# Weight passes over two blocks at a time: longer rows of 512-column and of 256-column products

**Trace summary.** The page is one execution under the profiler, slowest core; times in us unless marked ns, Lnnn a source line. Parts: engine busy times, 40 slices in busy tenths (PEclk is TensorE's granted clock), DMA queues, the critical chain, the costliest instruction groups (busy, mean ns, idle before and its releaser), DMA issues.

```text
span 2192.0 us, 29512 instructions
## 1 busy us (share of the span) xinstructions
PE 2155.9 (98%) x11798; PEld 1867.7 (85%) x11798; DVE 1277.5 (58%) x1858; ACT 1103.2 (50%) x1526; POOL 403.3 (18%) x176
## 2 busy tenths in 40 slices
PE   8999999999999999999999999999999999999998
PEld 7888988888988898888888888788888888888886
DVE  5544448765566337755577666665555545555556
ACT  4444554554364555545455455546535534544543
POOL 0000333431000333442006875000000000000000
PEclk9999999999999999999999999999999999999999
DMA  8666555655666555565656655545666666666664
GB/s 279 195 180 187 161 148 162 174 164 180 187 185 189 157 157 156 177 173 165 192 164 203 190 173 173 174 145 163 192 194 190 191 192 193 189 193 193 187 193 140
DMA packets 324376, 394.66 MB, mean 180 GB/s; under 512 B 20320, under 2 KB 252384, under 8 KB 323472
## 3 DMA queue, kind: packets, MB, share of 16 engines
q1 hardware_dynamic: 322592, 383.20, 58.1%
q0 software_dynamic: 1648, 9.58, 1.2%
HBM read 390.63 MB, written 2.10 MB: 179 GB/s over the span
## 4 chain that ended last, share of the span: by engine, by line
PE 95%; DVE 2%; ACT 1%; issue 1%; DMA 1%; SPq 0%; DVEq 0%; ACTq 0%
PE acc L646 34%; PE acc L661 18%; PE acc L663 12%; PE acc L648 12%; PE acc L649 12%; PE obank L738 1%; PE tb L587 1%; PE tb L716 1%; PE sbank L706 1%; DVE low L477 1%; PE sbank L764 1%; ACT high L877 0%; PE obank L739 0%; PE sbank L705 0%; ACT x_nat L1062 0%
## 5 line engine op out<-in xcount | busy, mean ns | idle before, releaser
L877 ACT ACTIVATE high<-raw 128x1024 fp32r<-128x1024 f32 (+1 forms) x729 | 763.2, 1050 | 808.7 <-PE acc L646 208.2
L477 DVE TENSOR_TENSOR low<-raw,high 128x1024 fp32r<-128x1024 f32 (+1 forms) x569 | 705.6, 1241 | 635.1 <-ACT high L877 632.3
L646 PE MATMUL acc<-xhl,high 128*128 128x512 f32 x3200 | 772.8, 392 | 4.1 <-ACT cb L1168 2.2
L646 PEld LDWEIGHTS acc<-xhl,high 128*128 128x128 f32 x3200 | 587.5, 189 | 118.4 <-issue 2.8
L477 POOL TENSOR_TENSOR low<-raw,high 128x1024 fp32r<-128x1024 f32 x160 | 395.7, 2478 | 732.8 <-ACT high L877 732.6
L661 PE MATMUL acc<-xhl,low 128*128 128x256 f32 x3200 | 434.7, 286 | 2.7 <-DVE low L477 1.4
L661 PEld LDWEIGHTS acc<-xhl,low 128*128 128x128 f32 x3200 | 415.5, 191 | 19.1 <-DVE xhl L1663 1.7
L648 PE MATMUL acc<-high,yhl 128*128 128x512 f32 (+1 forms) x1044 | 383.7, 374 | 1.4 <-DVE work L1537 1.4
L649 PE MATMUL acc<-high,yhl 128*128 128x512 f32 (+1 forms) x1044 | 382.2, 372 | 0.0
L663 PE MATMUL acc<-low,yhl 128*128 128x512 f32 (+1 forms) x1044 | 244.8, 375 | 0.4 <-DVE yhl L1639 0.2
L648 PEld LDWEIGHTS acc<-high,yhl 128*128 128x128 f32 x1044 | 197.0, 189 | 36.4 <-DVE work L1537 1.8
(11 more groups left out here) (206 smaller groups left out, 1273.7 us busy)
## 6 DMA issues: line engine op xcount, KB each, us to landing
raw<-in_w_in SPq DMA_DIRECT2D x336, 512.0 KB, 3.7
raw<-in_w_ff SPq DMA_DIRECT2D x256, 512.0 KB, 4.2
raw<-in_w_out SPq DMA_DIRECT2D x91, 512.0 KB, 4.4
raw<-in_w_mem_kv SPq DMA_DIRECT2D x32, 512.0 KB, 4.8
raw<-in_w_out SPq DMA_DIRECT2D x10, 256.0 KB, 2.7
x_nat<-in_mem SPq DMA_DIRECT2D x4, 512.0 KB, 7.8
x_nat<-in_x POOLq DMA_DIRECT2D x4, 512.0 KB, 6.2
yf<-in_ln_gain POOLq DMA_DIRECT2D x2, 1024.0 KB, 4.9
```

What stands on the lines that cost most here:

```text
L477: eng.tensor_tensor(part(low, g), part(raw, g), part(high, g).bitcast(F32), ALU.subtract).then_inc(ready, 1)
L646: ins = pe.matmul(acc[:, 2 * (c.acc % 2) + s, :], wh[:, t, at], vhl, start=first, stop=last)
L877: act.activation(part(high, g), part(raw, g), ACT.Copy).then_inc(high_ready, 1)
```

**Starting point.**

- Time, median of 3 runs: 2194.28 us (2192.26 to 2195.25)
- Profiled execution: its own time: 2193.77 us
- Its span, first to last instruction: 2192.0 us
- Mean granted clock of PE: 0.996
- PE busy: 2155.9 us, 98% of the span
- ACT busy: 1103.2 us, 50%
- DVE busy: 1277.5 us, 58%
- POOL busy: 403.3 us, 18%
- H products (L646): 3328, 392 to 408 ns each
- L products (L661): 3328, 284 to 286 ns each

**Computes.**

```python
# twice: hybrid_layer
h = x @ w_in                      # 2048 x 8278: queries, keys, values, gates, indexer
y_fox = fox_attention(...)        # 6 heads, decay by a cumulated forget gate
y_dsa = dsa_attention(...)        # 6 heads, keys chosen by a top-64 of indexer scores
y_mem = memory_attention(...)     # 4 heads on 256 memory rows
x = layer_norm(ALPHA * x + concat(gated) @ w_out)
# once: second_block
proj = rms_norm(h) @ w_in_2       # queries, keys, values, and two halves of a gated unit
h += rms_norm(concat(moba_attention, conformer_conv) @ w_out_2)
h += rms_norm(square(relu(rms_norm(h) @ w_ff1)) @ w_ff2)
```

**Patch.** For all flipped chunks but `nar`, `mk`, and the two `f1` chunks that are interleaved, the passes go over two blocks at a time. With H and L and the number of the block in its chunk, a chunk's order before is H0 L0 | L1 H1 | H2 L2 | L3 H3, and now H0 H1 L0 | L1 | L2 L3 H2 | H3. The bars are the places where a block is counted as used and small work may follow. The transposes inside a block (`between`) now stand ahead of the last pass of that block: ahead of L0, L1, H2 or H3. The same products are made in both orders. 98 chunks are changed.

```diff
-                if c.blocks.index(g) % 2:
-                    with_low(False)
+                n = c.blocks.index(g)
+                end = n == len(c.blocks) - 1
+                if c.flipped and k[0] not in ("nar", "mk") and k not in (("f1", 0, 0), ("f1", 0, 1)):
+                    if n == 0:
+                        with_high(g, True, False)
+                        with_high(g + 1, False, False)
+                    if n == 2:
+                        with_low(g, False)
+                        with_low(g + 1, False)
                     if between:
                         prob_transposes(*between)
-                    ins = with_high(False, g == c.blocks[-1])
-                else:
-                    with_high(g == c.blocks[0], False)
+                    ins = with_high(g, False, end) if n >= 2 else with_low(g, False)
+                elif n % 2:
+                    with_low(g, False)
                     if between:
                         prob_transposes(*between)
-                    ins = with_low(g == c.blocks[-1])
+                    ins = with_high(g, False, end)
+                else:
+                    with_high(g, n == 0, False)
+                    if between:
+                        prob_transposes(*between)
+                    ins = with_low(g, end)
```

More of the change, by code:

```diff
@@ L630, in weight_block, with tiles_of, with_high @@
                 operands_ready(c, i)
-                wh, wl = part(high, g), part(low, g)
-                tiles = [(t, c.kt0 + c.nk * i + t, s) for t in range(c.nk) for s in rows[:len(outs)]]
-                def with_high(start, stop):
+                def tiles_of(g):
+                    i = chunk_at[g][1]
+                    return [(t, c.kt0 + c.nk * i + t, s) for t in range(c.nk) for s in rows[:len(outs)]]
+                def with_high(g, start, stop):
                     pe.wait_ge(high_ready, g + 1)
-                    for t, kt, s in tiles:
+                    wh = part(high, g)
+                    for t, kt, s in tiles_of(g):
                         first, last = start and t == 0, stop and t == c.nk - 1
@@ L650, in with_high, with with_low @@
                     return ins
-                def with_low(stop):
+                def with_low(g, stop):
                     low_taken(pe, g)
-                    for t, kt, s in tiles:
+                    wl = part(low, g)
+                    for t, kt, s in tiles_of(g):
                         last = stop and t == c.nk - 1
```

**Effect.** Run time stayed within half a per cent, up by 0.50%.

| | before | after |
|---|---|---|
| median of 5 runs each | 2194.28 us | 2204.69 us |
| lowest to highest | 2192.26 to 2195.72 | 2202.85 to 2207.46 |
| the profiled execution | 2193.77 us | 2204.69 us |
| its span, mean granted clock | 2192.0 us, 0.996 | 2202.9 us, 0.995 |

The ratio is 1.0050, with a 95% interval of 1.0039 to 1.0062: the kernel became 10.4 us slower. The forecast was 2204.8 us, by a sum of +10.5.

A forecast was written before the change was run, and what follows sets the result against it. PE's back-to-back order was taken to bound the kernel. -2.4 + 7.4 + 1.2 + 0.8 + 1.8 + 1.7 = +10.5 us on 2193.77 gave 2204.3, forecast as a median of 2204.8 us; range 2197 to 2210.

The forecast's parts named there:

- What bounds the kernel: PE's order, back to back, sets the time (95% of the chain); only product distance and PE's waits can change it.
- Row changes: Over 98 chunks, 96 fewer pairs of changes between H and L at 0.025 us each: 2.4 us less.
- b = 44 to 72: Small work at a third block: values wait for ACT's probability copy, 0.7 to 0.83 us each, 7.4 in two layers.
- b = 124: Small work at a third block, ACT idle ahead of its copy: priced at nothing, up to 0.7 us.
- b = 119: Transposes in a second block: ACT's copy waits for block 118's release; stall 0.6 us, 1.2 us in two layers.
- The second block: Second block of layers, b = 62, 70, 78: values wait for the copy, 0.25 us each taken, 0.8 in all.
- `val` 0: PE waits for DVE's low parts of b = 10 and 11, with 8 H no longer covering: 1.8 us more.
- The clock: Idle PE in `val` 0 brings one more fall of the granted clock to 0.50: 1.7 us, bounds nothing and 1.7.
- Only the rows count: Rival, chance 0.17: ACT and DVE catch up or slack is wider; 2191.9 us, or up to 2198.6 with some stalls.
- Long rows run faster: Rival, chance 0.03: products behind the sixteenth of a row come 11 ns sooner, 34 us gained; 2173 us with stalls.
- More waits than I count: Rival, chance 0.10: POOL's low parts, b = 124 and DVE's rotation add some 15 places at 0.4 us; 2211 us.
- the 66 us: Estimate by the skill page's product gap, if long rows alone reached it, over 98 chunks: 66 us less; not adopted.

The follow-up runs named there:

- e5: Order H L H L H L H L in the 65 chunks without attention work, the rest as in the kernel before: 2196.18 us, ratio 1.0012.
- e3: Changed kernel, but ACT copies the transposed probabilities ahead of a high part where transposes stand in a second or third block: 2196.56 us, ratio 1.0012.
- e4: Changed kernel, but the scores come right behind a chunk's first pass of 8 H: 2199.83 us, ratio 1.0031.
- e7: Changed kernel with a fill of 20 unread products of 256 columns in the second wait of `val` 0: 2204.26 us, ratio 1.0054.
- e8: The changed kernel run again without any edit: 2202.34 us, one run.
- e9: The changed kernel run once more without any edit: 2202.69 us, one run.
- e1_clean_only: New order only in the 65 flipped chunks without attention work and outside `val` 0, the rest as before: 2191.89 us, ratio 0.9992.

**Why the prediction came out right, point by point.**

- **What bounds the kernel.** Right: each wait that appeared on PE stands in the time in full. Beside the waits only PE's own pace counts: row changes, rows cut by small work, and the clock.
- **Row changes, -2.4 us.** Right in kind, a little too large: the price is 0.02 us a pair and not 0.025 (-0.02 in a clean chunk, +0.04 for two more pairs in `e5`), so 96 pairs are -1.9 us. The starts in a timeline are rounded to 0.01 us, which leaves this much open; the term was bounded between 1.5 and 3.5 us.
- **b = 44 to 72, 0.7 to 0.83 us each, 7.4 in two layers.** Right in its places and in its total: 0.66 to 0.84 each, 7.7 in two. Of each, 0.39 to 0.62 us is a wait (0.7 to 0.83 was forecast); the remainder is in good part what stays in `e3` without a wait (0.11 to 0.19), which the working did not have. So the waits came out smaller than priced, and a cost that was left out made up for it. The copy's start, put 1.83 us later, came 1.82 us later counted from the chunk's start (234.25 less 225.01 before, 235.96 less 224.90 after), and the allowance of 0.10 us from the copy's end to PE's start was 0.14 at b = 44, 0.11 at b = 72 and 0.10 at b = 119.
- **b = 124, nothing.** Missed by 0.2 us a layer, which is gone when the copy comes first (0.01 in `e3`); within its bounds.
- **b = 119, 0.6 us.** Right: 0.56 and 0.58, of it 0.51 us a wait, by the mechanism named, block 118 released too late; `e4` shows that the scores have no part in it.
- **The second block, 0.8 us.** 0.26, 0.26 and 0.27, 0.8 in all, the number forecast. But it was picked between bounds of nothing and 0.83 each without a working, so this is luck; 0.10 to 0.11 of each stays when the copy comes first.
- **A gain that the sum did not have.** In the kernel before, PE waited 0.16 us for the copy at b = 74, behind a broken row. The new order takes that wait away: -0.39 us in each layer. The working looked for waits that come and not for those that go.
- **`val` 0, +1.8 us.** Right: 1.81 and 1.82 where no fall comes there (`e3`, `e4`, `e7`, `e8`), and both waits in their place.
- **The clock, +1.7 us.** The mechanism was there, its size was taken too surely. A fall cost 1.6 us here in the profiled execution and 1.3 in `e9` (growth 3.13), but behind this wait it came in 2 of 5 executions only. The sum took one whole fall, the upper of the bounds that the step gave, where the runs point to 0.6 to 2.0 us on average.

The growths of the table already hold what each chunk saved by its rows, so they add up without a row term of their own: -1.2 - 0.3 + 7.7 + 1.1 + 0.4 - 0.8 + 0.8 + 1.8 - 0.25 = +9.3, and with the fall of the profiled execution, 1.6, +10.9, which is what its span grew by. Between the medians it is +10.4, which leaves 1.1 for the clock. The forecast had +8.8 without the clock and 1.7 for it. Term by term, without the clock: the gain at b = 74 (0.8) was missing and b = 119 was 0.1 too high; row changes were taken 0.6 to 0.7 too favourable (the 65 clean chunks give 1.75 of the 2.4, and the other chunks' savings are inside their growths), b = 124 by 0.4 and the places at b = 44 to 72 by 0.3. The clock was taken 0.6 too high. That these nearly cancel, and the forecast met the median within 0.1 us, is luck; that it came within a microsecond or two rests on the waits, which were where the working put them.

The rivals fell by one row each. "Only the rows count" needed the values at b = 44 without idle time. "Long rows run faster" needed fewer than 7.28 us for 32 H. "More waits than I count" needed some 6 us more at further places; of the places it names, b = 124 gave 0.4 us in two layers and the others nothing beyond the sum, so it fell too. The Trainium skill (TensorE: Matmul & The Clock Gate, Back-to-back issue gap) gives N/2.4 plus 2.5 ns for the gap of a single warm product, 215.8 ns for 512 columns. This case's rows do not reach it at 16 or 32 in a row: (354.15 - 346.87) / 32 is 227.5 ns. The trace decides, and with it the 66 us that an estimate by that page would have given fall away.

**What to carry to other kernels.**

When an order is changed on the engine that sets the time, list each small operation that another engine has to answer, and compare for each how much later its request goes out with how much later its answer is wanted; the difference less the slack is the stall, and it goes into the time in full. Look at the waits that the kernel has too, since some may go. Where such stalls come from the answering engine's own list, moving the answer ahead of one piece of work that can wait can be worth more than the order itself: here one swap on ACT took back 8.1 of 10.4 us, while the longer rows gave 1.7 us where nothing stood in their way. The swap in the old order was not tried; there PE waited for this copy only at b = 74.

**What of the hardware was not expected.**

- The granted clock behind one and the same idle stretch of 2.44 us is a matter of the execution: 0.50 in one, 1.00 in another of the same program. At a layer boundary it fell in some executions although PE's longest idle stretch there was 0.75 us, with short transposes between. These falls, 2 to 5 in a profiled execution at 1.3 to 1.6 us, account for much of the spread of equal runs: those of `e1_clean_only` reach from 2188.80 us at a mean clock of 0.998 to 2195.24 at 0.994.
- A row that starts behind small work takes longer than its products, without any idle time in the trace. Behind the scores of b = 42, 8 L took 1.14 us before (228.90 to 230.04), and 24 L took 3.13 us in the changed kernel (230.61 to 233.74); at the pace of 16 L in 1.91 us they would take 0.95 and 2.87. What makes this up was not tried.
- Whether the fill saves time over many runs stays open: the growth at `val` 0 was 1.81 or 1.82 in three executions of three, but the medians, 2204.26 and 2204.69, lie within each other's range.
